# Interleaving the first weight tile with the input, and squaring the input on ScalarE instead of GpSimd, in a decoder step

### Which function is being tuned?

```python
def rmsnorm(x, g):
    xf = x.astype(jnp.float32)
    y = xf * lax.rsqrt(jnp.mean(xf * xf, axis=-1, keepdims=True) + RMS_EPS)
    return (y * g.astype(jnp.float32)).astype(x.dtype)

def trunk_layer(x, mem_k, mem_v, rw_shift, rw_s, ml_c, ml_n, ml_m, pool_buf, start, lp):
    xn = rmsnorm(x, lp['g_mix'])
    u = xn @ lp['w_in']
    u_rw, u_ml, u_pool, u_gate = jnp.split(u, IN_SPLITS, axis=-1)
    ...   # RWKV-7, mLSTM and pooling branches, gated merge, w_out
    x = x + cross_attend(rmsnorm(x, lp['g_xa']), mem_k, mem_v, lp['xa_wq'], lp['xa_wo'])
    x = x + hmoe(rmsnorm(x, lp['g_moe']), ...)
    return x, ...
```

### What was edited?

The transfer of weight tile 0 is cut in four quarters (four slices k each), each issued behind the transfer of the input that has the same slices, with a semaphore each. ACT rounds four slices of the input and then the quarter of the tile, four times over; PE waits in tile 0 for each quarter of `w_high` instead of the whole. POOL's 31 operations on the input are gone. In their place ACT squares the whole input (128 x 4608) in place, after it has rounded tile 2, and DVE sums over the 16 slices in one reduction after it has made `w_rest` of tile 2.

```diff
@@ DMA issue
             for n in range(4):
-                sp.dma_start(x[:, 4 * n:4 * n + 4, :], A["xT"][:, 4 * n:4 * n + 4, :]).then_inc(x_in[n], 16)
-            for t in range(SLOTS):
+                k = slice(4 * n, 4 * n + 4)
+                sp.dma_start(x[:, k, :], A["xT"][:, k, :]).then_inc(x_in[n], 16)
+                sp.dma_start(raw[:, 0, k, :].rearrange("p k n -> p (k n)"), A["w_main"][0, :, 512 * n:512 * n + 512]).then_inc(first_w[n], 16)
+            for t in range(1, SLOTS):
                 weights(t)
@@ PE
             def tile(t):
-                pe.wait_ge(w_high, t + 1)
+                if t:
+                    pe.wait_ge(w_high, t + 1)
...
                 for k in range(KD):
                     if t == 0:
+                        pe.wait_ge(*((first_high, k // 4 + 1) if k < 12 else (w_high, 1)))
                         pe.wait_ge(x_high, k + 1)
                         pe.wait_ge(x_rest, k + 1)
...
                 if t == SUM_AFTER:
                     pe.wait_ge(constants_in, 16)
-                    pe.wait_ge(squares, 2 * KD - 1)
+                    pe.wait_ge(squares, 2)
                     mm(ps[:, 7, 0:T], K("ones"), rstd[:, :], start=True, stop=True).then_inc(summed, 1)
@@ ACT
-            for k in range(KD):
-                if k % 4 == 0:
-                    act.wait_ge(x_in[k // 4], 16)
-                fn(x_h[:, k, :], x[:, k, :], ACT.Copy, scale=par("g_mix", k)).then_inc(x_high, 1)
-            for t in range(-1, O0):
+            for n in range(4):
+                act.wait_ge(x_in[n], 16)
+                for k in range(4 * n, 4 * n + 4):
+                    fn(x_h[:, k, :], x[:, k, :], ACT.Copy, scale=par("g_mix", k)).then_inc(x_high, 1)
+                act.wait_ge(first_w[n], 16)
+                fn(high[:, 0, 4 * n:4 * n + 4, :], raw[:, 0, 4 * n:4 * n + 4, :], ACT.Copy).then_inc(w_high if n == 3 else first_high, 1)
+            for t in range(O0):
                 split(t + 1)
+                if t == 1:
+                    act.wait_ge(x_rest, KD)
+                    fn(x[:, :, :], x[:, :, :], ACT.Square).then_inc(squares, 1)
@@ DVE
             for t in range(SUM_AFTER + 2):
                 rest(t)
+                if t == 2:
+                    dve.wait_ge(squares, 1)
+                    nc.vector.tensor_reduce(rstd[:, :], x[:, :, :].rearrange("p k t -> p t k"), AX.X, ALU.add).then_inc(squares, 1)
@@ POOL
-            for k in range(KD):
-                if k % 4 == 0:
-                    pool.wait_ge(x_in[k // 4], 16)
-                if k == 0:
-                    tt(rstd[:, :], x[:, k, :], x[:, k, :], ALU.mult).then_inc(squares, 1)
-                    continue
-                pool.wait_ge(squares, 2 * k - 1)
-                tt(square[:, :], x[:, k, :], x[:, k, :], ALU.mult).then_inc(squares, 1)
-                pool.wait_ge(squares, 2 * k)
-                tt(rstd[:, :], rstd[:, :], square[:, :], ALU.add).then_inc(squares, 1)
```

More of the change, by code:

```diff
@@ L230, in stage_front @@
         rstd = env["rstd"]
-        square, dn = placed("square", [P, T], "front", 10272), placed("dn", [P, T], "front", 10272)
+        dn = placed("dn", [P, T], "front", 10272)
         gt, nout = placed("gt", [P, 24], "front", 10560), placed("nout", [P, MLH, 9], "front", 10584)
@@ L245, in stage_front @@
         slot = [sem(f"f_slot{s}") for s in range(SLOTS)]
+        first_w, first_high = [sem(f"f_first{n}") for n in range(3)] + [slot[0]], sem("f_firsth")
         squares, rooted, summed, variance, inverse = (sem(f"f_{n}") for n in "squares rooted summed var inverse".split())
```

### What did one profiled run look like?

How to read it: one execution, slowest core, us unless ns; L and a number is a source line. 1 busy time by engine, 2 the same in 40 slices (tenths; PEclk the granted TensorE clock), 3 DMA queues, 4 the chain that set the end, 5 groups by cost and what they waited for, 6 DMA issues and landing times. The chain is left out here.

```text
span 2096.8 us, 33704 instructions
## 1 busy us (share of the span) xinstructions
PE 1861.6 (89%) x13379; PEld 1557.2 (74%) x13379; DVE 944.9 (45%) x1521; ACT 596.2 (28%) x838; POOL 394.8 (19%) x362
## 2 busy tenths in 40 slices
PE   6999999998999999999999899999968878777776
PEld 6999999996787877777887799999857544433332
DVE  5553445546465465654755544455424121122213
ACT  3343232323233133232332433334324110100112
POOL 6540003212120321212203000373013000000002
PEclk9999999999999999999999899999978988888987
DMA  6444344433222131222220544645642999999995
GB/s 251 161 161 172 121 164 163 156 133 109 73 90 87 55 112 62 90 92 68 94 82 20 187 181 154 252 161 194 259 176 81 384 430 431 431 432 431 431 431 247
DMA packets 46168, 409.33 MB, mean 195 GB/s; under 512 B 6532, under 2 KB 8328, under 8 KB 16136
## 3 DMA queue, kind: packets, MB, share of 16 engines
q1 hardware_dynamic: 46088, 408.17, 50.1%
HBM read 396.98 MB, written 11.18 MB: 195 GB/s over the span
## 5 line engine op out<-in xcount | busy, mean ns | idle before, releaser
L374 PE MATMUL ps<-x_high,w_high 128*128 128x288 f32 x928 | 255.6, 301 | 15.9 <-ACT w_high L536 15.5
L375 PE MATMUL ps<-x_rest,w_high 128*128 128x288 f32 x928 | 251.5, 298 | 0.0
L374 PEld LDWEIGHTS ps<-x_high,w_high 128*128 128x128 f32 x928 | 176.0, 190 | 18.9 <-ACT w_high L536 16.0
L375 PEld LDWEIGHTS ps<-x_rest,w_high 128*128 128x128 f32 x928 | 175.8, 189 | 0.5
L536 ACT ACTIVATE w_high<-w_raw 128x2048 fp32r<-128x2048 f32 x58 | 111.0, 1915 | 164.6 <-DMA w_raw<-in_w_main 83.2
L642 DVE TENSOR_TENSOR w_rest<-w_raw,w_high 128x2048 fp32r<-128x2048 f32 x58 | 140.2, 2420 | 23.2 <-ACT w_high L536 22.9
L1104 PE MATMUL ps<-x_high,r_high 128*128 128x288 f32 x512 | 145.4, 309 | 0.0
L379 PE MATMUL ps<-x_high,w_rest 128*128 128x288 f32 x928 | 133.1, 296 | 2.2 <-DVE w_rest L642 2.2
L1589 POOL TENSOR_TENSOR xm<-ring,const 128x512 f32<-128x512 f32 x56 | 72.3, 1291 | 324.8 <-DVE ring L1486 232.1
L1104 PE MATMUL ps<-rx_low,r_high 128*128 128x288 f32 x480 | 130.8, 298 | 0.0
L379 PEld LDWEIGHTS ps<-x_high,w_rest 128*128 128x128 f32 x928 | 126.9, 189 | 2.4 <-DVE w_rest L642 2.4
(11 more groups left out here) (569 smaller groups left out, 4331.0 us busy)
## 6 DMA issues: line engine op xcount, KB each, us to landing
w_raw<-in_w_main SPq DMA_DIRECT2D x58, 1024.0 KB, 4.9
ring<-in_w_g SPq DMA_DIRECT2D x32, 1024.0 KB, 4.8
half_a<-in_w_egu SPq DMA_DIRECT2D x16, 2048.0 KB, 18.4
half_b<-in_w_egu SPq DMA_DIRECT2D x16, 2048.0 KB, 22.8
ring<-in_w_u SPq DMA_DIRECT2D x32, 512.0 KB, 3.5
ring<-in_w_gate SPq DMA_DIRECT2D x8, 2048.0 KB, 7.8
ring<-in_w_out SPq DMA_DIRECT2D x8, 2048.0 KB, 8.2
half_d<-in_w_egu SPq DMA_DIRECT2D x8, 2048.0 KB, 22.4
```

Of the source, the lines that this page charges most:

```text
L374: mm(o, high[:, t % 2, k, :], x_h[:, k, :], start=(k == 0), stop=False)
L375: ins = mm(o, high[:, t % 2, k, :], x_l[:, k, :], start=False, stop=False)
```

### How long did it take before?

| what | value |
|---|---|
| time, median of 3 (lowest to highest) | 2097.08 us (2095.11 to 2097.81) |
| the profiled execution, its time / its span | 2098.55 us / 2096.8 us |
| PE busy | 1861.6 us (89%) |
| DVE / ACT / POOL busy | 944.9 (45%) / 596.2 (28%) / 394.8 us (19%) |
| PE busy in 0 to 15, 15 to 20, 20 to 25, 25 to 30 us | 0, 4.47, 2.45, 5.00 us |
| PE busy in 30 to 160, 160 to 250 us | 130.00, 88.69 us |
| POOL busy in 5 to 40 us | 31.98 us |
| DMA rate in 5 to 20 us | 425 to 426 GB/s |
| DMA rate in each of the last eight 52.4 us slices but the last | 430 to 432 GB/s |
| PE's waits on the transfers of the expert weights, last stage | 56.8 + 22.6 + 12.3 + 11.7 us |
| median landing time of a 1 MB weight tile | 4.9 us |

### What happened to the run time?

Change in run time: -0.29%.

The changed kernel took 2092.69 us (median of 9 executions, 2084.76 to 2092.84) against 2097.08 us before (median of 9, 2094.38 to 2098.50): a ratio of 0.9971, 95% interval 0.9960 to 0.9982. In a second comparison on another occasion it was 2090.84 against 2096.99 us, 0.9974 (0.9964 to 0.9985). The profiled execution took 2092.84 us, with a span of 2090.9 us, 5.9 us less than the span before.

What follows compares the result with a forecast made beforehand. With PE busy nearly without gap to 250 us, the start was bound by DVE, slowed by POOL, delaying tile 0's low pass. Starting it 6.0 us earlier, the moved work fitting in, gave 2091.0 us, 8 in 10 between 2087.5 and 2095.5.

Steps and rivals of the forecast that it cites:

- it alone brings nothing: First weight tile: PE's early start, from about 9 us, gains nothing by itself, since the last slice gates it.
- The clock falls in the gap as before.: PE's wait before the low pass of tile 0: the clock drops as in the kernel before; no gain counted.
- the shift carries through: Last stage, streaming expert weights: transfers start when buffers come free, so the 6.0 us won at the start reaches the end.
- the start of the low pass: PE on tile 0: low pass starts at 18.4 instead of 24.44 us, 6.0 us earlier.
- The moved work: ACT's square about 4.3 us and DVE's reduction 9.6 us, ending at 34.1 us, fit with about 2.5 us over.
- The step from there to `w_high` of tile 4: After `w_rest` of tile 3 at 36.4 us, `w_high` of tile 4 comes at 38.3 us, wanted at 41.
- The rival in which the reduction delays tile 4: Strided reduction over 3.5 ns an element, 16 us or more; `w_high` of tile 4 4 us late; 2101 us; slower 0.04.

### Why was the prediction right, and where some of its steps were not?

**The main cause.** The kernel went from 2097.08 to 2092.69 us mainly because POOL no longer squares the input beside DVE. That squaring held up DVE's split of the input, and the split set when PE could begin the low pass of the first weight tile, its 16 matmuls with `w_rest`. With POOL squaring, DVE's sixteen operations took 14.16 us; with the squares moved to ACT and DVE and nothing else changed they took 6.96 us, at the same pace of ACT (6.92 us both times). With the whole change the low pass began at 17.94 instead of 24.44 us and the front stage, up to the store of the token-shift state, ended 8.0 us earlier. The prediction read this from one comparison, 0.885 us for a slice of 128 x 288 here against 515 ns for the same operation elsewhere, and the run bore it out: 514 ns.

The collision is also visible from POOL's side: its operations of 0.67 to 0.90 us took 2.60 to 2.73 us when DVE was on a weight tile, and DVE's three tiles took 8.36 us in place of 6.79. The Trainium skill, page "SBUF — State Buffer", section "Who interferes with whom", says that a DVE instruction with two SBUF inputs contends with a GpSimd instruction that reads SBUF, and calls the port pair that the two share an exclusive lock. The trace agrees: POOL's 0.7 us operation grows to 2.60 us, about the length of DVE's 2.29 us one. The runs show that POOL's operations are the cause; that it is the ports is the page's account of it.

**The early start of PE is worth something only after DVE is free.** The prediction said that it alone brings nothing. With the first weight tile loaded and rounded in quarters and POOL still squaring, PE began 6.3 us earlier, and the low pass still began at 24.52 us and the front stage ended at the same hundredth of a microsecond. But with only the squares moved off POOL, PE became the limit (start 15.5 us, low pass at 21.86 us), and the front stage gained 4.2 us. The quarters brought the other 3.8 us, since most of PE's high pass (the 32 matmuls with `w_high`) then ran while ACT was still rounding the input. At the end of the kernel, 2095.03 us with the squares moved alone is a ratio of 0.9992 (0.9982 to 1.0001), not clear of noise; only both halves together are. So the quarters pay only once POOL no longer squares beside DVE.

**The step that failed first: "The clock falls in the gap as before."** This put nothing in the sum for PE's clock behind its wait for the low part of tile 0. It did not fall. PE's wait before the low pass shrank from 2.21 to 1.00 us, the granted clock from 25 to 30 us was 1.00 instead of 0.66, the low pass took 2.39 instead of 3.35 us, and the lead grew from 6.5 to 8.0 us. With DVE's 2.29 us operation on tile 0 made one time more in front of the pass, the wait was 3.33 us, the clock fell again, and the front stage was 4.1 us slower.

**The step that failed second: "the shift carries through".** The prediction took a microsecond won at the start for one won at the end. The lead carried through the front stage whole, and then 2.1 us of it were lost in the profiled execution. Three rounds of the RWKV stage took 85.3 instead of 84.4 us, each with PE at half clock for some 3.4 us; that took 2.7 us, and 0.7 came back in the last round, where the kernel before had the one slow round of its own. The medians (4.4 and 6.2 us in two comparisons) lie under the 8.0 us of the front stage as well. In the profiled execution the two errors, 2.0 us too little for the front stage (0.5 for the start of the low pass, 1.5 for the clock) and 2.1 us for what came after it, cancelled. That the forecast of 2091.0 us lies so close to the 2092.69 and 2090.84 us measured is therefore partly luck: the path was right, and two sizes on it were wrong in opposite directions.

**The moved work.** In the sum over the 16 slices, now a square on ACT and a reduction on DVE, the square was put at 4.3 us and took 4.04; the reduction was put at 9.6 us, from 2.08 ns an element of another reduction, and took 8.75 us, 1.90 ns an element. Both ended before PE needed what stood behind them: PE's waits in the first 60 us, 11.0 us in all, hold none for tiles 3 and 4. The tightest place was `w_rest` of tile 3, ready at about 34.9 us and wanted at 37.2, with 2.3 us over where 2.5 were forecast. The step from there to `w_high` of tile 4 was wrong and cost nothing: the prediction put it at 38.3 us, 1.9 us behind `w_rest` of tile 3, but it waits only for what DVE and PE do with tile 2 and for its own transfer, and was ready at 33.6 us. The rival in which the reduction delays tile 4 did not come about.

**What stays open.** What starts a half-clock stretch in the RWKV stage was not isolated. The same code had three in one execution and none in another, and the kernel with the squares moved alone had one in each of its seven rounds, so the edit does not by itself decide it. Where in a round they come is fixed: all fourteen, in five traces, begin 1.1 to 1.2 us behind the issue of a store of the RWKV state. That the time at which the stage runs decides whether one comes fits all the traces and is not shown. The spread of the times goes along with the clock: in the second nine executions of the changed kernel the three above 2093 us had a mean granted clock of 0.948 to 0.949 and the six below 0.950 to 0.954.

### What carries over to other kernels?

When an operation is slower in one place than the same shape elsewhere, look at what the neighbour engine does in that stretch: taking 31 GpSimd operations out from beside a chain of DVE operations halved the chain's time, though the same sum then cost ACT 4.04 and DVE 8.75 us, later, where nobody waited. Price a wait in front of TensorE twice, by its length and by the clock behind it. And measure a small gain at the end of the stage it acts on as well as at the end of the kernel, since later stages can give or take 2 us of it from one execution to the next.

### What did the runs show of the hardware that was not expected?

- Half-clock stretches come and go in the same code. A round of the RWKV stage takes 84.3 to 84.6 us without one and 85.1 to 85.4 us with one. Three rounds in a row had one with the whole change, two with the low part of tile 0 made twice, one with the quarters alone (85.20 us), one in the kernel before (85.09 us), and all seven, at 85.16 to 85.37 us, with the squares moved alone. One such stretch costs 0.7 to 0.9 us although it halves the clock for 3.4 us, half of which is 1.7 us; that PE is not the limit in all of it would explain the rest and is not shown.
- A wait of 1.00 us left the clock at 2.4 GHz, and waits of 2.21 us (before) and 3.33 us (the low part made twice) were followed by 1.2 GHz, worth about 1.5 us between the kernel before and the whole change. The clock fell not in the wait but 1.1 and 1.4 us after PE had begun again (25.5 against 24.44 us, 21.9 against 20.51 us).
- PE starts at 1.2 GHz, whatever the granted clock of the first stretches says: before, the view shows 1.00 from 15 to 20 us, but the matmuls start 0.24 us apart from 15.94 to 18.58 us and 0.13 us apart from 18.76 us on. With the quarters alone it shows 1.00 up to 30 us, while the matmuls are 0.24 us apart or more up to 28.16 us. In the first stretches the spacing, and not the granted clock, tells which it is. The Trainium skill, page "TensorE: Matmul & The Clock Gate", section "Wait — 56ns, not 53.3ns?", gives the spacing as the columns over the clock, and at 2.4 GHz some 2.5 ns more; for 288 columns that is an estimate of 240 ns at 1.2 GHz and 122.5 ns at 2.4, and the trace agrees to about 0.01 us.
